# Two-layer hybrid trunk step: scan state terms issued ahead of an output step, and a re-planned hand-over from the expert stage to the next norm

## The chip, the cores and the metric

One core of one Trainium2 chip. The time is device time of one launch, in microseconds (us). The core has TensorE (PE, matmuls; PEld is its weight load), VectorE (DVE), ScalarE (ACT), GpSimd (POOL) and SyncE (SP, which here only issues DMAs). Each engine runs its own list of instructions in order, and waits on semaphores for the others. PSUM, into which PE writes, has eight banks of 128 x 512 fp32.

## The reference

384 tokens (128 of a prompt, 256 of a grid), width 1024, two layers, everything in fp32:

```
layer 0:  h = modulate(rmsnorm(x));  x += gate * ([ssd(h), hyena(h)] @ w_out)
layer 1:  h = modulate(rmsnorm(x));  x += gate * ([neighbourhood(h), latent_attention(h)] @ w_out)
each:     x += gate * moe(modulate(rmsnorm(x)))
end:      rmsnorm(x)
```

`ssd` is a chunked scan of 16 heads in both directions, chunks of 128 tokens:

```
y_diag = (cb * decay_in) @ xdt                    # inside the chunk
states = (B * exp(cs_end - cs)).T @ xdt           # what the chunk adds to the state
y_off  = (C @ entering_state) * exp(cs)           # what entered the chunk
y = y_diag + y_off
```

`moe` picks one of 4 groups and 2 of its 8 experts for each token, and sums the two experts' outputs by weight: `w1*expert1(h) + w2*expert2(h)`.

## The kernel before

Tokens lie in three tiles of 128: t=0 is the prompt, t=1 and 2 are the grid. Tiles by token are [128 tokens, 1024], handled in two halves h=0 and h=1 of 512 columns (`wide(h)`); transposed ones are `hT` [128 channels, 8, 384].

**The plan of banks.** Which PSUM bank every result uses is decided when the program is built. `bank_plan` lists all 484 results (jobs) in the order in which PE writes them, each with the engine that reads it out, and, for some, a bank by number. `bank_order` gives the others the next bank in a ring (`at`), which only jobs without a number move on. `open_bank`, at the start of each result, makes PE wait until the previous job in that bank has been read out (`took`). So a job that is given a number changes the bank, and thereby the wait, of every job without a number after it, up to the end of the program. PE works strictly in the order of the list.

**The scan** (`QUADS`: twelve steps, tile t times four groups q of four heads). At step n, PE first makes the decays of step n+1 ("E": two 128x512 matmuls), then the output "y" of step n, on a tile t>0 with the entered state's part `yoffs` as extra matmuls; every y of a tile t>0 waits for ("off",t,1,1), the last of the four products C @ state of that tile. DVE at step n makes the weights of step n+1 (`weigh`, `decay_product`, after ACT has taken the exponential of E), takes the output of step n, and then, at the steps of `OFF_AFTER`, scales the products into `yoffs` (`state_terms`). Steps 0 to 3 are tile 0, step 4 is the first of tile 1. Before, the products (1,1) come after the output of step 3.

**The end of an expert stage.** The stage runs 2 experts of 64 slots at a time, with the weights streaming in. The outputs of all but the last pair go to memory at `outs_d` and come back by token in `yg[t]` [128, 2 choices, 1024]: SP issues `row_loads`, tile 0 by halves, after the last store. The last pair's outputs do not go through memory: they are in `ob`, taken from PSUM by ACT (first half, `take_down`) and DVE (second half). For each t, h PE makes `last` = diag(w1) @ yg[t][:,0] + pick_slot @ ob, which adds the first choice and the last pair's rows. DVE's `combine` adds the second choice (L2669), multiplies by the gate rows `gff` (L2673), and POOL (tiles 0 and 1, L2941) or DVE (tile 2, L2676) adds the result to the residual `xR`. ACT's `measure` sums squares, DVE's `root` inverts, ACT and DVE scale the two halves (`xn`), and PE transposes them (`scaled`, L917), from where ACT and DVE write `hT` (`take_scaled`, L1772 and L2213). The latent projections `lat` of layer 1 follow, tile 0 first (`first_tile`), then `kr` (four row groups, L1579) and `qk`. The same code ends layer 1, but with the final norm, which needs no transposes.

**The output projection of layer 1** (`second_outward`): for t=1, 2 PE makes `odout` (t,0), then transposes tile t-1 of the next norm (("xn","ffn1",t-1,h)), then `odout` (t,1). `odout` (1,0) and (1,1) have banks 2 and 3 by number; the transposes take theirs from the ring. DVE's `add_gated` reads an `odout` out in two instructions (L2226, L2227).

## Time and profile before

| | us |
|---|---|
| median of 3 runs | 1292.66 (1292.32 to 1295.64) |
| the profiled execution's own time | 1294.83 |
| its span (first to last instruction) | 1293.0 |
| PE / DVE / ACT / POOL busy | 1203.5 / 455.5 / 323.5 / 228.8 |
| scan, steps -1 to 11 | about 166 to 234 |
| expert stage of layer 0 | about 578 to 812 |
| norm, projections, attention of layer 1 | about 812 to 986 |
| output projection and routing of layer 1 | about 986 to 1054 |
| expert stage of layer 1 and its end | about 1054 to 1293 |

Times of rows are microseconds from the start of the span, durations in microseconds; what stands in square brackets is how long the engine had been idle before, and what ended it. Lines L... are those of the kernel before; L913 is PE's helper for every matmul, L917 for every transpose. A 128x512 fp32 matmul is two records. A wait that names an engine which had long been done was ended by something else, often a DMA.

### The profile page before, as it was taken

Reading aid. Unit: us, or ns where it says so; the run is one execution under the profiler, and the core shown is the slowest. Engines: PE = TensorE matmul, PEld = TensorE weight load, DVE = VectorE, ACT = ScalarE, POOL = GpSimd, SP = SyncE. Lnnn points to the kernel's source line nnn. Section 1 sums busy time; section 2 is a strip of 40 time slices with the busy share of each in tenths; the row PEclk is TensorE's granted clock in tenths of the full one; section 3 lists DMA queues with packets and bytes.
Section 4 is the critical chain, followed back from the end, with each engine's and each line's share of the span. In section 5 each row is a group of like instructions: output and inputs, shape, how many; then the busy total and the mean of one; then the engine's idle time right before and its main releaser. Section 6 shows DMA issues by size and latency. Waiting matters only on the chain.

```text
span 1293.0 us, 16813 instructions
## 1 busy us (share of the span) xinstructions
PE 1203.5 (93%) x6474; PEld 676.4 (52%) x6474; DVE 455.5 (35%) x961; ACT 323.5 (25%) x829; POOL 228.8 (18%) x279
## 2 busy tenths in 40 slices
PE   4999998999999999989999878899999989999787
PEld 2455654555455555466555443755455576555443
DVE  1443078643237861152111112323374261111114
ACT  4213365301022300141111112414253331111112
POOL 1000053200033420111212111345010011212101
PEclk9999999999999999999999999899999999999999
DMA  9997830476850019439999998953330879999995
GB/s 342 336 387 274 315 108 1 165 278 244 327 178 1 22 44 387 177 120 394 419 418 418 420 421 355 371 83 50 138 110 1 325 262 419 419 419 420 421 420 207
DMA packets 94515, 343.14 MB, mean 265 GB/s; under 512 B 12734, under 2 KB 16532, under 8 KB 69617
## 3 DMA queue, kind: packets, MB, share of 16 engines
q1 hardware_dynamic: 73680, 309.47, 61.0%
q0 software_dynamic: 13872, 25.78, 7.3%
q10 hardware_dynamic: 6897, 6.97, 1.5%
q8 instruction: 46, 0.75, 0.2%
q14 instruction: 20, 0.16, 0.0%
HBM read 340.35 MB, written 28.43 MB: 285 GB/s over the span
## 4 chain that ended last, share of the span: by engine, by line
PE 75%; DMA 14%; DVE 4%; POOL 3%; issue 2%; ACT 2%; SPq 0%; DVEq 0%; ACTq 0%; POOLq 0%
PE bank L913 66%; PE bank L917 5%; DMA arena<-in_moe_w_down_dram 5%; DMA ring<-in_moe_w_down_dram 4%; DMA ring<-in_moe_w_up_dram 3%; PE bank L944 3%; DMA ring<-in_w_ada_dram 1%; PE bank L990 1%; PE bank L1664 1%; POOL ring L2848 1%; POOL hT L2851 1%; POOL arena L2851 1%; DMA arena<-in_hy_freq_dram 0%; DVE arena L2669 0%; POOL arena L2804 0%
## 5 line engine op out<-in xcount | busy, mean ns | idle before, releaser
L913 PE MATMUL bank<-ring,arena 128*64 128x256 f32 (+3 forms) x2592 | 422.5, 429 | 34.9 <-DMA ring<-in_moe_w_up_dram 12.2
L913 PEld LDWEIGHTS bank<-ring,arena 128*64 128x64 f32 (+1 forms) x2592 | 213.1, 143 | 215.6 <-issue 111.4
L913 PE MATMUL bank<-hT,ring 128*128 128x384 f32 (+2 forms) x928 | 295.6, 476 | 1.7 <-DVE hT L2256 1.7
L913 PEld LDWEIGHTS bank<-hT,ring 128*128 128x128 f32 x928 | 173.1, 193 | 120.6 <-issue 18.1
L913 PE MATMUL bank<-arena 128*64 128x256 f32 (+7 forms) x858 | 130.6, 396 | 6.7 <-DVE arena L2339 2.9
L2635 DVE TENSOR_TENSOR hT<-hT,bank 128x256 f32<-128x256 f32 x32 | 13.5, 421 | 242.4 <-ACT hT L2006 242.4
L913 PEld LDWEIGHTS bank<-arena 128*64 128x64 f32 (+3 forms) x858 | 62.2, 144 | 57.1 <-issue 35.0
L2006 ACT ACTIVATE hT<-bank 128x256 f32<-128x256 f32 x32 | 12.3, 384 | 231.2 <-PE bank L913 231.2
L917 PEld LDWEIGHTS bank<-cst,hT 128*128 128x128 f32 x368 | 46.7, 190 | 38.7 <-issue 34.5
L2640 DVE COPY arena<-bank 128x512 f32<-128x512 f32 x32 | 22.1, 691 | 121.2 <-PE bank L913 101.6
L913 PE MATMUL bank<-ring,hT 128*128 128x512 f32 x144 | 63.0, 594 | 0.0
L917 PE MATMUL bank<-cst,hT 128*128 128x128 f32 x368 | 59.5, 294 | 2.9 <-DVE hT L2635 2.2
L2910 POOL COPY scr<-arena 128x1 int32 x28 | 5.1, 182 | 265.2 <-ACT arena L2017 156.3
L2017 ACT ACTIVATE arena<-bank 128x512 f32<-128x512 f32 x32 | 19.1, 597 | 118.8 <-PE bank L913 101.9
L917 PE MATMUL bank<-cst,arena 128*128 128x128 f32 (+2 forms) x214 | 30.4, 287 | 16.1 <-DMA cst<-in_k_cst_dram 9.8
L2804 POOL TENSOR_TENSOR arena<-arena,scr 128x512 f32<-128x512 f32 x12 | 18.5, 1538 | 150.9 <-DVE arena L2315 138.1
L913 PEld LDWEIGHTS bank<-ring,hT 128*128 128x128 f32 x144 | 27.0, 190 | 31.8 <-issue 31.7
L2893 POOL DMA_INDIRECT hT<-rows,scr x32 | 32.8, 1024 | 54.6 <-PE bank L917 22.1
L913 PE MATMUL bank<-arena,cst 128*128 128x512 f32 (+2 forms) x84 | 41.0, 605 | 1.5 <-DVE arena L2669 1.2
L917 PEld LDWEIGHTS bank<-cst,arena 128*128 128x128 f32 (+2 forms) x214 | 26.3, 149 | 27.6 <-issue 10.4
L2402 DVE TENSOR_SCALAR arena<-arena,par 128x385 f32<-128x385 f32 x24 | 11.6, 482 | 81.7 <-ACT arena L1907 81.7
L913 PE MATMUL bank<-arena,ring 128*128 128x128 f32 (+2 forms) x256 | 38.3, 307 | 1.8 <-POOL ring L2848 1.3
(335 smaller groups left out, 1218.9 us busy)
## 6 DMA issues: line engine op xcount, KB each, us to landing
ring<-in_moe_w_up_dram SPq DMA_DIRECT2D x28, 2048.0 KB, 21.0
ring<-in_moe_w_down_dram SPq DMA_DIRECT2D x26, 2048.0 KB, 18.4
ring<-in_w_ada_dram SPq DMA_DIRECT2D x24, 2048.0 KB, 15.9
ring<-in_moe_w_gate_dram SPq DMA_DIRECT2D x24, 2048.0 KB, 21.1
ring<-in_ev_w_in_dram SPq DMA_DIRECT2D x10, 2048.0 KB, 11.5
arena<-in_moe_w_gate_dram SPq DMA_DIRECT2D x8, 2048.0 KB, 13.2
arena<-in_moe_w_down_dram SPq DMA_DIRECT2D x6, 2048.0 KB, 22.3
ring<-in_ev_w_out_dram SPq DMA_DIRECT2D x4, 2048.0 KB, 16.7
```

The costliest lines, as they stand in the source:

```text
L913: return nc.tensor.matmul(out, lhsT, rhs, start=start, stop=stop_, skip_group_check=True)
L917: return nc.tensor.transpose(out, in_, ident[0:n, 0:n])
L944: last = nc.tensor.matmul(ps[32 * g:32 * g + 32, :], conds[l][:, k, at:at + 32], w[:, k, :], start=b == first and k < 4, stop=(l, b) in AD ...
L990: last = nc.tensor.matmul(ps[32 * q:32 * q + 32, :], conds[0][:, k, 22 - 2 * j:54 - 2 * j], w[:, k, :], start=j == 0 and k < 4, stop=j == ...
L1664: nc.tensor.matmul(ps[a][:, 0:nk], qrT[rp, r, q0:q0 + P], krT[rp, keys], start=False, stop=True, tile_position=(j * ROPE, 0), skip_group_c ...
L2017: A_(ob[:, 0:512], banks[5][:, :], ACT.Copy).then_inc(s["d_act"], 1)
L2635: TT(hid[:, b, :], sg[:, b, :], banks[2 + b][:, HID:2 * HID], mult).then_inc(s["hid"], 1)
L2640: COPY(ob[:, 512:1024], banks[6][:, :]).then_inc(s["d_dve"], 1)
L2804: nc.gpsimd.tensor_tensor(m2, cbb[:, q // 2, :].unsqueeze(1).to_broadcast([P, 4, P]), dts[:, 1, t, hs].unsqueeze(2).to_broadcast([P, 4, P] ...
L2848: nc.gpsimd.tensor_tensor(y1, y1, yadd[(3 * turn - 3 + i) % 2], ALU.add).then_inc(S("spec"), 1)
L2851: nc.gpsimd.tensor_tensor(at, at, decay[b][:, s + t, :], ALU.mult).then_inc(S("pq"), 1)
L2893: nc.gpsimd.indirect_dma_start(xs[:, b, :], None, rows_d[l], bass.IndirectOffsetOnAxis(ap=at, axis=0), bounds_check=T - 1, oob_is_err=False)\
```

## The change

Four edits:

1. Scan: the products (1,1) and their scaling move ahead of the output of step 3, on PE and on DVE.
2. End of the expert stage, tile 0: ACT multiplies `yg[0][:,0]` by w1 in place, ahead of its `take_down` of the last pair. PE's `last` for t=0 is then `pick_slot @ ob` alone; DVE adds the first choice to the second from SBUF, then adds `last` in an instruction of its own. The addition to `xR` of (2,0) moves from DVE to POOL.
3. Bank plan: the six transposes of `mix1` and `lat` 0 to 2 and `kr` get banks by number. Ten jobs leave the ring, so what follows without a number lies two banks further back.
4. Routing: two semaphores become one (both exponentials wait for both differences).

```
-OFF_AFTER = {1: (1, 0), 3: (1, 1), 5: (2, 0), 6: (2, 1)}
+OFF_AFTER = {1: (1, 0), 5: (2, 0), 6: (2, 1)}
+OFF_AHEAD = {3: (1, 1)}
@@ bank_plan
-        scaled("mix1", t)
+        scaled("mix1", t, own=((0, 1), (5, 6), (3, 4))[t])
-        job(("lat", c) if c < 3 else ("kr",), "act", ("od", 3) if c == 3 else None)
+        job(("lat", c) if c < 3 else ("kr",), "act", ("od", 3) if c == 3 else None, (0, 1, 2, 7)[c])
@@ PE, scan (and the same in DVE's loop, ahead of full(dve, "y", t, q))
+                    if step in OFF_AHEAD:
+                        state_terms(*OFF_AHEAD[step])
                     outputs(step, t, q)
@@ PE, end of the expert stage
-                        pe.wait_ge(S("yg0%d" % h if t == 0 else "yg%d" % t), 16 * (l + 1))
-                        if t == 1:
-                            pe.wait_ge(s[("d_act", "d_dve")[h]], 2 * r)
-                        mm(ps[:, :], diag0[:, t, :], yg[t][:, 0, wide(h)], True, False)
+                        if t:
+                            pe.wait_ge(S("yg%d" % t), 16 * (l + 1))
+                            if t == 1:
+                                pe.wait_ge(s[("d_act", "d_dve")[h]], 2 * r)
+                            mm(ps[:, :], diag0[:, t, :], yg[t][:, 0, wide(h)], True, False)
                         pe.wait_ge(s[("d_act", "d_dve")[h]], 2 * r)
-                        mm(ps[:, :], pick_slot[:, t, :], ob[:, wide(h)], False, True).then_inc(done, 1)
+                        mm(ps[:, :], pick_slot[:, t, :], ob[:, wide(h)], t == 0, True).then_inc(done, 1)
@@ ACT
                 take_hidden(n, 1)
+                for h in range(2):
+                    act.wait_ge(S("yg0%d" % h), 16 * (l + 1))
+                    A_(yg[0][:, 0, wide(h)], yg[0][:, 0, wide(h)], ACT.Copy, scale=ysw[:, 0:1]).then_inc(S("first_choice"), 1)
                 take_down(n, 1, 16 * r)
@@ DVE, combine(t, h)
+                    if t == 0:
+                        dve.wait_ge(S("yg0%d" % h), 16 * (l + 1))
+                        dve.wait_ge(S("first_choice"), 2 * l + h + 1)
+                        link(STT(out=y, in0=y, scalar=ysw[:, NT + t:NT + t + 1], in1=yg[0][:, 0, wide(h)], op0=mult, op1=add))
+                        full(dve, "last", l, t, h)
+                        take(TT(y, y, bank("last", l, t, h), add))
-                    if t == 2:
+                    if (t, h) == (2, 1):
                         TT(xR[:, t, wide(h)], xR[:, t, wide(h)], y, add).then_inc(S("xup2"), 1)
@@ POOL
-                for t in range(2):
-                    for h in range(2):
+                for t, h in ((0, 0), (0, 1), (1, 0), (1, 1), (2, 0)):
```

How the instructions stand. DVE's list in the scan, at steps 3 and 4, before: L2346 is `decay_product`, L2362 and L2365 take an output, L2335 and L2339 are `state_terms`, L2321 and L2323 `weigh`.

```order
L2346 TENSOR_TENSOR arena<-arena 128x512 [waits m2_used,act_took]
L2362 SCALAR_TENSOR_TENSOR bank<-arena,par,bank 128x128 [waits pe_done]
L2362 SCALAR_TENSOR_TENSOR bank<-arena,par,bank 128x128
L2365 TENSOR_TENSOR arena<-arena,bank 128x2x128 [waits dve_chain]
L2335 TENSOR_TENSOR bank<-bank,scr 128x512 [waits pe_done,dve_took]
L2339 TENSOR_TENSOR arena<-arena,bank 128x512 [waits dve_chain]
L2335 TENSOR_TENSOR bank<-bank,scr 128x512 [waits pe_done]
L2339 TENSOR_TENSOR arena<-arena,bank 128x512 [waits dve_chain]
L2321 TENSOR_TENSOR rstd<-arena,scr 128x512
```

The same place of the changed kernel, whose line numbers are 9 to 11 higher there.

```order
L2355 TENSOR_TENSOR arena<-arena 128x512 [waits m2_used,act_took]
L2344 TENSOR_TENSOR bank<-bank,scr 128x512 [waits pe_done,dve_took]
L2348 TENSOR_TENSOR arena<-arena,bank 128x512 [waits dve_chain]
L2344 TENSOR_TENSOR bank<-bank,scr 128x512 [waits pe_done]
L2348 TENSOR_TENSOR arena<-arena,bank 128x512 [waits dve_chain]
L2373 SCALAR_TENSOR_TENSOR bank<-arena,par,bank 128x128 [waits pe_done]
L2373 SCALAR_TENSOR_TENSOR bank<-arena,par,bank 128x128
L2376 TENSOR_TENSOR arena<-arena,bank 128x2x128 [waits dve_chain]
L2330 TENSOR_TENSOR rstd<-arena,scr 128x512
```

The four instructions of the state terms have moved ahead of the three that take the output of step 3; what comes before and after stands where it stood.

PE's list in the output projection of layer 1, before: the end of `odout` (1,0), the transposes of tile 0 in two halves of four (L917), the start of `odout` (1,1). `turn_took`, `act_took` and `dve_took` are waits for a bank that another engine has to read out; `xn0` and `xn1` are the transposes' inputs.

```order
L913 MATMUL bank<-ring,hT 128x512 [waits act_took]
L917 MATMUL bank<-cst,arena 128x128 [waits xn0,turn_took]
L917 MATMUL bank<-cst,arena 128x128 x3
L917 MATMUL bank<-cst,arena 128x128 [waits xn1,dve_took]
L917 MATMUL bank<-cst,arena 128x128 x3
L913 MATMUL bank<-ring,hT 128x512 [waits act_took]
L913 MATMUL bank<-ring,hT 128x512 x6
```

The same place of the changed kernel, where L917 is the helper for matmuls and L921 that for transposes.

```order
L917 MATMUL bank<-ring,hT 128x512 [waits act_took]
L921 MATMUL bank<-cst,arena 128x128 [waits xn0,dve_took]
L921 MATMUL bank<-cst,arena 128x128 x3
L921 MATMUL bank<-cst,arena 128x128 [waits xn1,act_took]
L921 MATMUL bank<-cst,arena 128x128 x3
L917 MATMUL bank<-ring,hT 128x512 [waits dve_took]
L917 MATMUL bank<-ring,hT 128x512 x6
```

No instruction has moved, but the waits have: by the plan the transposes of tile 0 go to banks 2 and 3 where they went to 4 and 5. Bank 2 held `odout` (1,0), so the first transpose waits for DVE to read that out; bank 3 is the one of `odout` (1,1), which now waits for DVE to read out the second half's transposes.

ACT's list at the end of the expert stage, in the changed kernel: L2018 is `take_hidden`, L2023 `take_down` of the last pair.

```order
L2018 ACTIVATE arena<-bank 128x256 [waits down_done0,ht_done0]
L2046 ACTIVATE arena<-arena,scr 128x512 [waits yg00]
L2046 ACTIVATE arena<-arena,scr 128x512 [waits yg01]
L2022 REGISTER_ALU [waits down_done0]
L2023 ACTIVATE arena<-bank 128x512 [waits stored0_0]
```

Before, the two L2046 were not there; `yg00` and `yg01` are the landings of the two halves of `yg[0]`.

## Rows read from the trace of the kernel before

**Rows 1.** The chain that ended last: start, us, what.
```profile
202.05 19.98 PE bank L913 x100
...
1011.00 13.74 PE bank L913 x32
```

**Rows 2.** Timeline of the scan, steps 3 to 5: start, us, engine, line, out<-in, count.
```profile
198.18 0.61 DVE L2362 SCALAR_TENSOR_TENSOR bank<-arena,par,bank 128x128 f32<-128x128 f32 x2
...
199.16 0.69 DVE L2335 TENSOR_TENSOR bank<-bank,scr 128x512 f32<-128x512 f32 x1
...
202.05 0.44 PE L913 MATMUL bank<-arena 128*64 128x128 f32 x4 [2.93 <-DVE arena L2339]
...
203.07 3.51 PE L913 MATMUL bank<-arena,cst 128*128 128x512 f32 x4
...
207.25 0.81 DVE L2346 TENSOR_TENSOR arena<-arena 128x512 f32<-128x512 f32 x1 [0.92 <-ACT arena L1894]
...
208.47 0.61 DVE L2362 SCALAR_TENSOR_TENSOR bank<-arena,par,bank 128x128 f32<-128x128 f32 x2 [0.41 <-PE bank L913]
```

**Rows 3.** Stretches: us, busy of PE, PEld, DVE, ACT, POOL, granted clock, DMA, GB/s.
```profile
43.00:46.40 3.40, 1.89 (x12) 1.53 (x11) 1.66 (x6) 1.32 (x4) 0.78 (x1) 1.00 1.05 387
46.40:49.80 3.40, 3.40 (x6) 1.69 (x6) 0.04 (x1) 1.58 (x5) 1.00 (x2) 0.50 1.05 386
...
203.39:206.80 3.41, 3.41 (x5) 1.35 (x4) 2.88 (x6) 0.18 (x1) 1.86 (x2) 0.50 0.00 0
```

**Rows 4.** Timeline of the end of layer 0's expert stage.
```profile
800.04 0.60 ACT L2017 ACTIVATE arena<-bank 128x512 f32<-128x512 f32 x1 [3.87 <-PE bank L913]
...
804.71 1.10 PE L913 MATMUL bank<-arena,cst 128*128 128x512 f32 x2 [1.16 <-DVE arena L2669]
...
806.76 0.75 DVE L2669 SCALAR_TENSOR_TENSOR arena<-arena,scr,bank 128x512 f32<-128x512 f32 x1 [1.64 <-PE bank L913]
...
812.99 0.69 DVE L2676 TENSOR_TENSOR xR<-xR,arena 128x512 f32<-128x512 f32 x1
...
815.11 3.68 PE L917 MATMUL bank<-cst,arena 128*128 128x128 f32 x16 [3.29 <-DVE arena L2673]
...
817.12 1.36 DVE L2213 TENSOR_SCALAR hT<-bank,gmod,mod 128x128 f32<-128x128 f32 x4 [0.74 <-PE bank L917]
...
818.59 5.05 PE L913 MATMUL bank<-hT,ring 128*128 128x128 f32 x32
```

**Rows 5.** DMAs from 785 us: issues, KB each, median us to landing.
```profile
arena<-expert_rows SPq DMA_DIRECT2D x2, 512.0 KB, 3.9
```

**Rows 6.** Issue of these loads (ns min/median/max, first and last start us).
```profile
L869 SPq DMA_DIRECT2D arena<-expert_rows x2: 371/422/472, 795.8 to 796.2; - x2
```

**Rows 7.** Timeline at `kr` and the first `qk`.
```profile
838.02 5.43 PE L913 MATMUL bank<-hT,ring 128*128 128x384 f32 x16
838.16 0.49 ACT L2063 ACTIVATE arena<-bank 128x384 f32<-128x384 f32 x1 [0.97 <-PE bank L1579]
```

**Rows 8.** Timeline of layer 1's output projection, tile 1.
```profile
1009.97 1.04 PE L917 MATMUL bank<-cst,arena 128*128 128x128 f32 x8
...
1010.84 13.90 PE L913 MATMUL bank<-ring,hT 128*128 128x512 f32 x32
1010.90 0.69 DVE L2227 TENSOR_TENSOR xR<-xR,bank 128x512 f32<-128x512 f32 x1
...
1011.51 1.36 DVE L2213 TENSOR_SCALAR hT<-bank,gmod,mod 128x128 f32<-128x128 f32 x4
```

**Rows 9.** Timeline of the last microseconds.
```profile
1283.34 0.69 DVE L2676 TENSOR_TENSOR xR<-xR,arena 128x512 f32<-128x512 f32 x1
...
1286.24 2.72 DVE L2760 SCALAR_TENSOR_TENSOR xR<-xR,small,bank 128x512 f32<-128x512 f32 x4
```

**Rows 10.** Timeline of two `weigh` products in the scan.
```profile
180.97 2.41 DVE L2321 TENSOR_TENSOR arena<-arena,scr 128x512 f32<-128x512 f32 x1
...
189.78 0.68 DVE L2321 TENSOR_TENSOR rstd<-arena,scr 128x512 f32<-128x512 f32 x1
```

More of the change, by code:

```diff
@@ L176, in bank_plan @@
                 job(("cb", t + 1), "dve")
+            if step in OFF_AHEAD:
+                for g in range(2):
+                    job(("off", *OFF_AHEAD[step], g), "dve")
             job(("y", t, q), "dve")
@@ L1184, in _ @@
                         chunk_scores(t + 1)
+                    if step in OFF_AHEAD:
+                        state_terms(*OFF_AHEAD[step])
                     outputs(step, t, q)
@@ L1987, in moe @@
                 A_(scr[:, 510:511], eps[:, 0:1], ACT.Exp)
-                act.wait_ge(S("gl"), l + 1)
+                act.wait_ge(S("gl"), 2 * l + 2)
                 A_(rsc_g, rsc_g, ACT.Exp).then_inc(S("ge"), 1)
-                act.wait_ge(S("el"), l + 1)
-                A_(rsc_e, rsc_e, ACT.Exp).then_inc(S("ee"), 1)
+                A_(rsc_e, rsc_e, ACT.Exp).then_inc(S("ge"), 1)
                 A_(spare, eps[:, 0:1], ACT.Silu)
@@ L2030, in moe @@
                 n = 2 * r - 1
-                for t in range(NT):
+                for t in range(1, NT):
                     A_(diag0[:, t, :], ident, ACT.Copy, scale=ysw[:, t:t + 1])
@@ L2042, in measure @@
                     for h in range(2):
-                        act.wait_ge(S("xup2") if t == 2 else S("xup"), 2 * l + h + 1 if t == 2 else 4 * l + 2 * t + h + 1)
+                        act.wait_ge(S("xup2") if (t, h) == (2, 1) else S("xup"), l + 1 if (t, h) == (2, 1) else 5 * l + 2 * t + h + 1)
                         squares(t, h)
@@ L2358, in _ @@
                     decay_product(step + 1, *QUADS[step + 1])
+                if step in OFF_AHEAD:
+                    state_terms(*OFF_AHEAD[step])
                 full(dve, "y", t, q)
@@ L2571, in moe @@
                 TT(rsc_g.rearrange("p (t g) -> p t g", t=NT), gl, over(gm_, NG), sub).then_inc(S("gl"), 1)
-                TT(rsc_e, m2_, m1, sub).then_inc(S("el"), 1)
+                TT(rsc_e, m2_, m1, sub).then_inc(S("gl"), 1)
                 full(dve, "pos", l)
@@ L2609, in moe @@
                 one_hot(slice(CAP, T))
-                dve.wait_ge(S("ge"), l + 1)
+                dve.wait_ge(S("ge"), 2 * l + 2)
                 link(RED(gs_, rsc_g.rearrange("p (t g) -> p t g", t=NT), AX_X, add))
-                dve.wait_ge(S("ee"), l + 1)
                 link(TS(w_, rsc_e, 1.0, None, add))
@@ L2666, in combine @@
                     y = yg[t][:, 1, wide(h)]
-                    full(dve, "last", l, t, h)
-                    dve.wait_ge(S("yg0%d" % h if t == 0 else "yg%d" % t), 16 * (l + 1))
-                    take(STT(out=y, in0=y, scalar=ysw[:, NT + t:NT + t + 1], in1=bank("last", l, t, h), op0=mult, op1=add))
+                    if t == 0:
[4 more added lines that the diff above has]
+                        take(TT(y, y, bank("last", l, t, h), add))
+                    else:
+                        full(dve, "last", l, t, h)
+                        dve.wait_ge(S("yg%d" % t), 16 * (l + 1))
+                        take(STT(out=y, in0=y, scalar=ysw[:, NT + t:NT + t + 1], in1=bank("last", l, t, h), op0=mult, op1=add))
                     took(dve, "last", l, t, h)
@@ L2937, in moe @@
                 store(0)
-                for t in range(2):
-                    for h in range(2):
-                        pool.wait_ge(S("weighed"), 2 * NT * l + 2 * t + h + 1)
-                        nc.gpsimd.tensor_tensor(xR[:, t, wide(h)], xR[:, t, wide(h)], yg[t][:, 1, wide(h)], ALU.add)\
-                            .then_inc(S("xup"), 1)
+                for t, h in ((0, 0), (0, 1), (1, 0), (1, 1), (2, 0)):
+                    pool.wait_ge(S("weighed"), 2 * NT * l + 2 * t + h + 1)
+                    nc.gpsimd.tensor_tensor(xR[:, t, wide(h)], xR[:, t, wide(h)], yg[t][:, 1, wide(h)], ALU.add)\
+                        .then_inc(S("xup"), 1)
             moe(0)
-            pool.wait_ge(S("xup2"), 2)
+            pool.wait_ge(S("xup"), 5)
+            pool.wait_ge(S("xup2"), 1)
             dma(kctok.rearrange("p (h c) -> p h c", h=AH), A["cache_na_k"][0, 0].rearrange("h t c -> t h c")).then_inc(S("nactx_in"), 16)
```

## The prediction

> **What bounds the kernel now.** I read the chain that ended last first. It says where a microsecond counts: PE is on it nearly without a gap from the scan to the expert stage of layer 0, and again through the projections of layer 1; two of its pieces are [rows 1], one just behind the moved state terms, one in the output projection of layer 1. Inside the expert stages the chain is mostly weight DMAs, but their stream starts only with the first gather of the stage, so whatever comes before a stage moves it as a whole. Hence each place of the change counts by what ends last there, and the places add up. Second, the timeline around each place: who waited, for how long, and for whom [rows 2, 4, 7 to 9]. Third, the stretches with the granted clock, because PE idles at the places of the change [rows 3]. Last, the plan of banks, before and now, job by job: it is the only part of the change that reaches beyond its own place.
>
> **Scan, first edit.** PE waited 2.93 us for the products (1,1) before the output of step 4, and started that at 202.05 [rows 2]. DVE took the output of step 3 first (198.18), and began the state terms at 199.16: 0.98 us. These now swap, so the products are ready 0.98 us sooner, at about 200.95, and PE starts at 201.1. DVE itself ends the pair when it did, so all its later work stays until it waits: 0.92 for the exponential of E (207.25), and 0.41 for PE's output (208.47), both because PE was late [rows 2]. The lower end is therefore 0.98 us, since PE is the chain from 202.05 on [rows 1]. The upper end comes from the clock: behind the wait it was granted 0.50, the lower of the two levels, 1.2 GHz, over 203.39 to 206.80 [rows 3], and the four records of E took 3.51 us [rows 2], half of which (1.75) is the low clock's. If PE's shorter wait (about 2.0 us) leaves the clock at 2.4 GHz, the gain is 0.98 + 1.75 = 2.7. If it falls at the same moment as now, PE has done a microsecond more of E before it falls, and about 1.7 is gained. I take 2.0. On PE the products change places with the output of step 3, which nobody is waiting for; their banks (0 and 1 for 1 and 2) were read out earlier, so no wait is added: zero, and the same for the semaphore edit of the routing, where the second difference is made right behind the first: zero.
>
> **End of layer 0's expert stage.** PE idled 3.29 us before the first transposes at 815.11 [rows 4], because their bank was that of the last gate row, free only with the last `combine`. By the new plan the transposes of tile 0 can go at about 812. But this is not what ends last: `hT` of tile 0 is written by ACT and DVE after they have scaled tile 1, which hangs on DVE's `root` behind `combine` (2,1). DVE ended that at 817.12 + 1.36 = 818.48, and PE's projections began at 818.59 [rows 4]. What moves `root` is one addition to `xR` (L2676, 0.69 us) that goes from DVE to POOL [rows 4]; with its gap, 0.7. The 0.74 that DVE then waited for PE's transposes can go as well: between 0.7 and 1.4. ACT's own chain, scaling of tile 1 and then four read-outs, follows `root` directly and allows little more than the 0.7; I take 1.0.
>
> What I cost at nothing here: ACT now waits for both halves of `yg[0]` ahead of its last `take_down`. They are issued at 795.8 and 796.2 [rows 6] and land 3.9 later [rows 5], 799.7 and 800.1; a 128x512 ACTIVATE is 0.60 [rows 4]; so `take_down`, which started at 800.04, starts at 800.7 to 801.2, and PE's `last` of tile 0 is as much later. Behind it PE needs tile 1 of `yg`: it sat idle 1.16 us before 804.71 although the DVE instruction named had long ended, which is that landing [rows 4]. With two 128x512 matmuls gone on top, PE has more than 2 us to spare. DVE gets one more addition per half (0.69 each, as L2676), and had 1.64 us of idle time before 806.76 [rows 4]. I expect tile 1 to start at most 0.1 to 0.2 late.
>
> **`kr` to `qk`.** The first `qk` had a bank that was long free. Now it has bank 7, that of `kr`, the job just before it. PE started `qk` at 838.02; ACT read `kr` out from 838.16 to 838.65 [rows 7]. PE waits until then: +0.7, on the chain, with nothing to hide it (lower end 0.6, upper 0.8).
>
> **Output projection of layer 1.** This is the largest term, and lies 195 us behind the edit. The ten jobs that got numbers moved the ring, and the transposes of tile 0 now fall on banks 2 and 3, the numbers of `odout` (1,0) and (1,1). PE finished `odout` (1,0) and went on to the transposes without a gap; now the first waits until DVE has added that output, 1010.90 + 0.69 = 1011.59 [rows 8]. The eight take 1.04 [rows 8]: 1012.7. DVE reads the second half out in 1.36 [rows 8]: about 1014.15, and only then may `odout` (1,1) start, which started at 1010.84. That is 3.4 us, and PE is the chain there [rows 1, 8]. Lower end 3.2 (tighter hand-overs), upper 3.6.
>
> The two new waits, 1.7 and 1.5 us with one microsecond of transposes between, come within 4.4 us. The clock has fallen after less: in 43.00 to 46.40 PE was busy 1.89 of 3.40 us, and the next stretch was granted 0.50 [rows 3]. A low stretch of 3.4 us costs half its length on a PE-bound piece: +1.7. In a run in which the clock does not fall it is zero; I take 1.7, as the wait is longer than the one in that row.
>
> **End of layer 1.** The same `combine` ends the kernel. DVE alone sets the last microseconds: L2676 of (2,0), 0.69 us, stands before the `root` and the final products at 1286.24 [rows 9]. It goes to POOL: -0.7, less about 0.1 for the later start of tile 1: -0.6. Lower end -0.3, upper -0.7.
>
> **The sum.** -2.0 - 1.0 + 0.7 + 3.4 + 1.7 - 0.6 = +2.2 us against the profiled execution's own 1294.83 (span 1293.0, 1.83 around it), so about 1297.0 for a profiled one. That execution lies 2.2 above the median of the three runs; the terms are differences and carry over: 1292.66 + 2.2 = 1294.9.
>
> **The port that DVE and POOL share.** A `weigh` product, both of whose inputs lie in SBUF, took 0.68 us, and 2.41 where POOL ran a tensor operation [rows 10]; the additions with a PSUM input at the expert stage's end show nothing of the kind. The new DVE instruction that adds the first choice to the second has two SBUF inputs, and that of (0,1) becomes ready at the moment when POOL gets (0,0). If DVE is first by a hair, nothing happens, as in my sum; if POOL is, up to 2.41 - 0.68 = 1.7 us are lost, at both ends.
> The Trainium skill ("SBUF — State Buffer", section "Who interferes with whom") says this as a rule: a VectorE instruction with two SBUF inputs and a GpSimd one that reads SBUF exclude each other for the whole instruction, and the order of issue decides who waits. By that rule, the trace agrees [rows 10], and the instruction that is in question is the one this change adds.
>
> **The rivals.**
> - The stall without the clock. As forecast, but the clock stays up behind the output projection: 1294.9 - 1.7 = 1293.2. For it: the 3.3 us are broken by transposes. Against: the row quoted.
> - The waits on banks cost nothing, because they end sooner than I read them: no +3.4, +1.7, +0.7, which gives 1289.1; with the scan's gain at its upper end 1288.4. For it: the order shows waits only, and DVE is idle before both. Against: each start and end is a row, and PE has nothing else to do in its list.
> - The scan's gain doesn't appear: the edit swaps two jobs, and DVE's total is unchanged. Then 1294.9 + 2.0 = 1296.9. For it: DVE's list ends the pair at the same time. Against: DVE waited twice behind it for PE [rows 2].
> - Slower: the shared port. At (0,1) POOL's addition starts first, and DVE's new instruction waits 1.3 to 1.7 us at the end of both expert stages; tile 1 then starts late on DVE, which has no idle time left. It decides from about 0.3 us of loss on. 1294.9 + 2 x 1.45 = 1297.8.
>
> **How the numbers follow.** Forecast 1294.9: 0.44. Stall without the clock, 1293.2: 0.26. Waits cost nothing, 1289.1: 0.11. No gain in the scan, 1296.9: 0.09. Shared port, 1297.8: 0.10. Bounds of the unknown terms around the forecast: scan 0.98 to 2.7, norm 0.7 to 1.4, together about 1.5 to each side. What a measurement of this kernel can tell from no change is 0.3%, 3.9 us: below 1288.8 or above 1296.5. Below lies half of the third case (0.05); above, most of the last two with the upper edge of the first, 0.17; within, 0.78. The range for 8 in 10 leaves out the third case's lower half and the top of the last: 1290.3 to 1297.6.
>
> **What would show it.** In the profile of the changed kernel: the idle time of PE before the output of step 4 is near 2.0 us and not 2.9. The first transposes after layer 0's experts start near 812, but PE's projections only a microsecond earlier than now, relative to the stage. PE idles 0.7 us before the first `qk`. In the output projection of layer 1 PE idles about 1.7 us before the transposes, on DVE's L2227 of before, and about 1.5 behind them, on DVE's read-out; the granted clock falls behind that. DVE's first-choice instruction of (0,1) takes 0.75 us. The prediction is wrong if these two idle times in the output projection are missing, if ACT's `take_down` delays tile 1 by more than half a microsecond, or if the new DVE instruction shows over a microsecond.

## The result, and the profile after

| | before | after |
|---|---|---|
| median, us (runs) | 1291.82 (20) | 1297.49 (20) |
| lowest to highest | 1288.79 to 1295.64 | 1294.49 to 1303.89 |
| ratio, 95% interval | 1 | 1.0041 [1.0031, 1.0050] |
| profiled execution, us | 1294.83 | 1297.41 |
| its span, us; mean granted clock | 1293.0; 0.993 | 1295.6; 0.993 |

The change made the kernel slower by 0.41%, 5.3 us. The time lies in the predicted range, at its upper edge, 2.6 us over the predicted one. The change itself was forecast at +2.2 us, and the interval of the measured one is 4.0 to 6.5. A second measurement of the changed kernel, among the experiments, gave 1.0038.

How far the changed kernel's profiled execution is ahead or behind at six marks shows where the time went. In front of the scan's step 4 it is 2.36 ahead (202.05 against 199.69), but 1.24 of that is older than the change: the low-clock stretch of 46.4 to 49.8 [rows 3] is missing from this execution. At the last `take_hidden` of layer 0 it is 2.51 ahead (795.78 against 793.27), at the first projections behind layer 0's experts 2.57 (818.59 against 816.02). At the start of layer 1's expert stage it is 1.96 behind (1050.32 against 1052.28): of the 4.5 us between, 3.35 are the two waits on banks in the output projection, 0.70 is the wait at `qk`, and the rest is mostly the low-clock stretch at the start of the projections, of which PE runs through 3.5 us of its work here and 2.6 before. At the last `take_hidden` it is 1.54 behind, at the final products 2.63 (1286.24 against 1288.87): the kernel's end lost another 1.1.

The scan: start, us, engine, line, out<-in, count, idle time before. PE waits 1.71 where it waited 2.93 [rows 2], and E behind it takes 1.98 for 3.51:
```profile
198.85 0.69 DVE L2348 TENSOR_TENSOR arena<-arena,bank 128x512 f32<-128x512 f32 x1
199.46 0.61 DVE L2373 SCALAR_TENSOR_TENSOR bank<-arena,par,bank 128x128 f32<-128x128 f32 x2
...
199.69 0.44 PE L917 MATMUL bank<-arena 128*64 128x128 f32 x4 [1.71 <-DVE arena L2348]
...
200.71 1.98 PE L917 MATMUL bank<-arena,cst 128*128 128x512 f32 x4
```

The first `qk` behind `kr`: PE now waits for ACT's read-out of `kr` (835.93 + 0.49), where it had started ahead of it [rows 7]:
```profile
835.93 0.49 ACT L2072 ACTIVATE arena<-bank 128x384 f32<-128x384 f32 x1 [0.97 <-PE bank L1586]
...
836.56 3.79 PE L917 MATMUL bank<-hT,ring 128*128 128x384 f32 x11 [0.70 <-ACT arena L2072]
```

Layer 1's output projection, where PE had no gap [rows 8]. The transposes wait for DVE's addition of the first output, the second product for the read-out of the transposes:
```profile
1009.42 0.69 DVE L2236 TENSOR_TENSOR xR<-xR,bank 128x512 f32<-128x512 f32 x1
...
1010.16 1.09 PE L921 MATMUL bank<-cst,arena 128*128 128x128 f32 x8 [1.51 <-DVE xR L2236]
...
1011.29 1.37 DVE L2222 TENSOR_SCALAR hT<-bank,gmod,mod 128x128 f32<-128x128 f32 x4 [1.19 <-PE bank L921]
...
1012.71 14.00 PE L917 MATMUL bank<-ring,hT 128*128 128x512 f32 x32 [1.46 <-DVE hT L2222]
```

The end of layer 0's expert stage, ACT, PE, DVE and POOL together:
```profile
797.77 0.72 ACT L2046 ACTIVATE arena<-arena,scr 128x512 f32<-128x512 f32 x1 [0.78 <-DMA arena<-expert_rows]
798.40 0.58 ACT L2023 ACTIVATE arena<-bank 128x512 f32<-128x512 f32 x1
...
799.12 1.96 PE L917 MATMUL bank<-arena 128*128 128x512 f32 x4 [1.71 <-ACT arena L2023]
...
800.32 0.69 DVE L2682 TENSOR_TENSOR arena<-arena,bank 128x512 f32<-128x512 f32 x1 [1.44 <-PE bank L917]
...
801.77 1.86 DVE L2680 SCALAR_TENSOR_TENSOR arena<-arena,scr 128x512 f32<-128x512 f32 x1
...
801.82 1.26 POOL L2957 TENSOR_TENSOR xR<-xR,arena 128x512 f32<-128x512 f32 x1 [13.16 <-DVE arena L2690]
...
805.10 0.75 DVE L2686 SCALAR_TENSOR_TENSOR arena<-arena,scr,bank 128x512 f32<-128x512 f32 x1
```
Two things are to be seen. `take_down` (L2023) starts 5.13 us after `take_hidden` (793.27), where it was 4.26 (795.78 to 800.04 [rows 4]), since it stands behind the scaling of a half that had only just landed. And DVE's new sum of (0,1), L2680, lasted 1.86 us, beside a POOL addition that started 0.05 us later. DVE has no gap from 800.32 on, so both delays reach tile 1.

The chain of that stretch says the same: before, it ran through PE's products here; now it runs through the landing of the first choice, ACT, one product of PE and then DVE alone:
```profile
793.38 4.37 DMA arena<-expert_rows
...
797.77 0.04 ACT arena L2046
...
798.40 0.58 ACT arena L2023
...
801.77 1.87 DVE arena L2680
```

The last microseconds, to be held against [rows 9]; the addition of (2,0) has gone, but all begins later than before:
```profile
1288.07 0.69 DVE L2693 TENSOR_TENSOR xR<-xR,arena 128x512 f32<-128x512 f32 x1
...
1288.87 2.72 DVE L2777 SCALAR_TENSOR_TENSOR xR<-xR,small,bank 128x512 f32<-128x512 f32 x4
```

### The profile page after: what moved, and what is told of

Its sections match the earlier page's. It is cut to its first block, busy times and chain, and to the rows that moved or that the text cites. A ratio compares the mean times of both kernels' runs of the same rounds, so it can differ in the third digit from the quotient of the medians.

```text
span 1295.6 us, 16806 instructions
## 1 busy us (share of the span) xinstructions
PE 1198.7 (93%) x6466; PEld 674.3 (52%) x6466; DVE 458.7 (35%) x963; ACT 325.5 (25%) x831; POOL 231.9 (18%) x281
## 4 chain that ended last, share of the span: by engine, by line
PE 69%; DMA 17%; DVE 5%; issue 4%; POOL 3%; ACT 2%; SPq 0%; DVEq 0%; POOLq 0%; ACTq 0%
PE bank L917 61%; DMA ring<-in_moe_w_down_dram 7%; PE bank L921 5%; DMA ring<-in_moe_w_up_dram 3%; PE bank L948 2%; DMA expert_rows<-arena,scr 2%; DMA ring<-in_ev_w_in_dram 2%; DMA ring<-in_w_ada_dram 1%; DMA arena<-expert_rows 1%; PE bank L1671 1%; DVE arena L2690 1%; POOL ring L2865 1%; POOL hT L2868 1%; POOL arena L2868 1%; DVE arena L2686 0%
## 5 line engine op out<-in xcount | busy, mean ns | idle before, releaser
L917 PE MATMUL bank<-ring,arena 128*64 128x256 f32 (+3 forms) x2592 | 422.5, 429 | 34.5 <-DMA ring<-in_moe_w_up_dram 12.3
L917 PEld LDWEIGHTS bank<-ring,arena 128*64 128x64 f32 (+1 forms) x2592 | 213.1, 143 | 215.2 <-issue 111.3
L917 PE MATMUL bank<-hT,ring 128*128 128x384 f32 (+2 forms) x928 | 294.0, 474 | 3.4 <-DVE hT L2265 1.8
L917 PEld LDWEIGHTS bank<-hT,ring 128*128 128x128 f32 x928 | 172.6, 193 | 120.7 <-issue 16.2
L917 PE MATMUL bank<-arena 128*64 128x256 f32 (+7 forms) x858 | 130.4, 396 | 8.5 <-ACT arena L2023 3.3
L917 PEld LDWEIGHTS bank<-arena 128*64 128x64 f32 (+3 forms) x858 | 62.1, 144 | 59.5 <-issue 38.7
L921 PEld LDWEIGHTS bank<-cst,hT 128*128 128x128 f32 x368 | 46.8, 190 | 38.8 <-issue 34.2
L917 PE MATMUL bank<-ring,hT 128*128 128x512 f32 x144 | 63.1, 594 | 1.5 <-DVE hT L2222 1.5
L921 PE MATMUL bank<-cst,hT 128*128 128x128 f32 x368 | 59.7, 295 | 2.9 <-DVE hT L2645 2.2
L921 PE MATMUL bank<-cst,arena 128*128 128x128 f32 (+2 forms) x214 | 29.6, 280 | 19.1 <-DMA cst<-in_k_cst_dram 9.7
L2023 ACT ACTIVATE arena<-bank 128x512 f32<-128x512 f32 x32 | 19.1, 596 | 110.9 <-PE bank L917 93.8
L917 PEld LDWEIGHTS bank<-ring,hT 128*128 128x128 f32 x144 | 27.0, 190 | 33.5 <-issue 31.7
L921 PEld LDWEIGHTS bank<-cst,arena 128*128 128x128 f32 (+2 forms) x214 | 25.2, 145 | 30.7 <-issue 15.4
L917 PE MATMUL bank<-arena,ring 128*128 128x128 f32 (+2 forms) x256 | 38.3, 307 | 1.8 <-POOL ring L2865 1.3
L2916 POOL DMA_INDIRECT expert_rows<-arena,scr x30 | 30.8, 1026 | 41.6 <-POOL scr L2927 24.2
```

The costliest lines, as they stand in the source:

```text
L917: return nc.tensor.matmul(out, lhsT, rhs, start=start, stop=stop_, skip_group_check=True)
L921: return nc.tensor.transpose(out, in_, ident[0:n, 0:n])
L2023: A_(ob[:, 0:512], banks[5][:, :], ACT.Copy).then_inc(s["d_act"], 1)
L2916: nc.gpsimd.indirect_dma_start(outs_d[l], bass.IndirectOffsetOnAxis(ap=idxc[:, 2 + b:3 + b], axis=0), ob, None, bounds_check=2 * T - 1, oo ...
```

## The experiments

Each ratio is against the kernel before, on the same chip. The experiments ran in groups (1 to 4; then 5 to 8; then 9 with the second run of 8; then the second run of 5), each group on one chip. One kernel run in two groups gave 1.0021 and 1.0042 (8), so a difference of 0.002 between groups shows nothing by itself.

**1. The scan alone.** The kernel before, with edit 1:
```
-OFF_AFTER = {1: (1, 0), 3: (1, 1), 5: (2, 0), 6: (2, 1)}
+OFF_AFTER = {1: (1, 0), 5: (2, 0), 6: (2, 1)}
+OFF_AHEAD = {3: (1, 1)}
```


> The kernel before with the first edit alone (state terms (1,1) ahead of the output of step 3). Theory: PE's wait before the output of step 4 falls from 2.93 to about 1.7 us and the whole gains 1.0 to 2.7 us, 1.6 most likely, ratio 0.9988. Rival (the scan's gain doesn't appear because DVE's list ends the pair when it did): ratio 1.000, and the distance from the output of step 4 to the first gather is longer by what PE's wait is shorter.

Measured: 1291.48, ratio 0.9984 [0.9973, 0.9995], -2.1 us. PE's wait was 1.71 and E took 1.98, as in the changed kernel:
```profile
200.93 0.44 PE L917 MATMUL bank<-arena 128*64 128x128 f32 x4 [1.71 <-DVE arena L2345]
...
201.95 1.98 PE L917 MATMUL bank<-arena,cst 128*128 128x512 f32 x4
```
The scan's gain is real; the rival without it falls, if narrowly (its 1.000 is just outside the interval).

**2. The bank numbers alone.**
```
-        scaled("mix1", t)
+        scaled("mix1", t, own=((0, 1), (5, 6), (3, 4))[t])
...
-        job(("lat", c) if c < 3 else ("kr",), "act", ("od", 3) if c == 3 else None)
+        job(("lat", c) if c < 3 else ("kr",), "act", ("od", 3) if c == 3 else None, (0, 1, 2, 7)[c])
```


> The kernel before with the new bank numbers alone. Theory: PE waits 0.7 us before the first qk, and 1.5 + 1.5 us around the transposes in layer 1's output projection, +4.1 us; the transposes behind layer 0's experts give back 0.4 to 0.7; together +3.5, ratio 1.0027, and up to 1.7 more where the clock falls behind the waits. Rival (the ring costs nothing, the loss of the whole change lies in the ends of the expert stages): ratio 0.9995 or less.

Measured: 1298.10, ratio 1.0031 [1.0018, 1.0044], +4.0 us. It shows the changed kernel's two waits to the hundredth:
```profile
1011.84 1.09 PE L917 MATMUL bank<-cst,arena 128*128 128x128 f32 x8 [1.51 <-DVE xR L2227]
1014.39 1.99 PE L913 MATMUL bank<-ring,hT 128*128 128x512 f32 x4 [1.46 <-DVE hT L2213]
```
So numbers written for the end of layer 0, acting 195 us later, cost 4.0 us [2.3, 5.7] by themselves, which is the larger part of the loss.

**3. The end of the expert stage alone** (first choice weighed by ACT, (2,0) added by POOL, the routing semaphore):
```
+                for h in range(2):
+                    act.wait_ge(S("yg0%d" % h), 16 * (l + 1))
+                    A_(yg[0][:, 0, wide(h)], yg[0][:, 0, wide(h)], ACT.Copy, scale=ysw[:, 0:1]).then_inc(S("first_choice"), 1)
                 take_down(n, 1, 16 * r)
```


> The kernel before with the second edit alone (ACT weighs tile 0's first choice, POOL adds (2,0)), and the routing's semaphore. Theory: DVE's new instruction at (0,1) takes 1.86 us for 0.75 at both ends, and ACT's take_down starts about 1 us late, so the addition that went to POOL is more than lost: +0.3 to +0.6 at the end of layer 0's stage and +1.1 at that of layer 1's, +1.5 us, ratio 1.0012. Rival (the first choice's new way is hidden, only the moved addition counts): -1.3 us, ratio 0.999.

Measured: 1293.62, ratio 1.0007 [0.9995, 1.0019]: no gain, and the rival's 0.999 is outside. The profile surprised me. All four of DVE's new sums took 0.75, and POOL's first addition paid in their place, at both ends (here layer 1's):
```profile
1275.17 1.83 POOL L2957 TENSOR_TENSOR xR<-xR,arena 128x512 f32<-128x512 f32 x1 [13.40 <-DVE arena L2690]
```

**4. The changed kernel with the ring set forward** by two banks at the first `qk`, so that `qk` leaves `kr`'s bank and the output projection gets free ones:
```
     for i, (_, _, _, bank) in enumerate(PLAN):
+        if i == JOB[("qk", 0)]:
+            at = (at + 2) % 8
```


> The changed kernel with the ring set forward by two banks at the first qk, so that every job behind it has the bank it had before. Theory: the waits at qk and in layer 1's output projection go, 4.1 us and the clock's share with them: 4 to 5.5 us below the changed kernel, +0.0 to +1.3 against the kernel before, ratio 1.0003. Rival (these waits are not what costs): ratio 1.003 or more against the kernel before, as the changed kernel.

Measured: 1293.10, ratio 1.0005 [0.9993, 1.0017]. Both waits are gone from its profile, and with them 3.6 thousandths of the changed kernel's 4.1: the plan costs 4.7 us by this pair, give or take 2.0. That the waits cost more than the 4.05 us that they last can't be told from it.

**5. The same without the path of the first choice**, run twice. Tile 0 is weighed on PE again; POOL keeps the addition of (2,0):
```
-                for h in range(2):
-                    act.wait_ge(S("yg0%d" % h), 16 * (l + 1))
-                    A_(yg[0][:, 0, wide(h)], ...).then_inc(S("first_choice"), 1)
...
-                        link(STT(out=y, in0=y, scalar=..., in1=yg[0][:, 0, wide(h)], op0=mult, op1=add))
```


> The scan's edit, the bank numbers of tile 0, 1 and 2 with the ring set forward by two banks at qk (so that neither kr to qk nor the output rows of layer 1 wait), and POOL's addition of (2,0); the path of the first choice is that of the kernel before (diagonal product on PE, one addition on DVE), so ScalarE's take_down of the last group isn't behind two scalings. Theory (parts add up; the first-choice path costs about 1 us at each exit through the port and the late take_down): scan -2.0, exit of layer 0 -0.7 to -1.0, exit of layer 1 -0.3 to 0: about 3 us below the kernel before, ratio 0.9978, and 3.5 us below the run that differs from it in the first-choice path alone (1.0005). Rival (the first-choice path is worth what it was said to be worth, and what the run of the parts lost was something else): ratio 0.9995 or above.

> The variant without the path of the first choice and with the ring set forward by two banks at qk, once more (scan's edit, bank numbers of the last norm's tiles, GpSimd's addition of (2,0)). Theory (the gain of 0.998 is this kernel's, -2.0 for the scan and about -0.5 at each exit): ratio 0.997 to 0.9985. Rival (the call in which it ran was low as a whole, as the heated kernel's 1.0021 there against 1.0042 in the next call hints): 0.9995 to 1.000.

Measured: 1290.57, ratio 0.9980 [0.9969, 0.9992], and on another chip 1290.43, 0.9984 [0.9972, 0.9995]. This version beats both kernels, by 2.1 to 2.6 us the one before. In its first profile ACT's `take_down` comes 4.26 after `take_hidden` (792.33), and DVE's (0,1) is a sum with a PSUM operand, which took 0.75 although it started 0.22 us behind a POOL addition:
```profile
796.59 0.60 ACT L2024 ACTIVATE arena<-bank 128x512 f32<-128x512 f32 x1 [3.87 <-PE bank L919]
...
799.98 1.26 POOL L2948 TENSOR_TENSOR xR<-xR,arena 128x512 f32<-128x512 f32 x1 [12.21 <-DVE arena L2681]
...
800.20 0.75 DVE L2677 SCALAR_TENSOR_TENSOR arena<-arena,scr,bank 128x512 f32<-128x512 f32 x1 [0.31 <-PE bank L919]
```

**6. Experiment 4, with POOL's first addition held back** until DVE has weighed (0,1):
```
-                    pool.wait_ge(S("weighed"), 2 * NT * l + 2 * t + h + 1)
+                    pool.wait_ge(S("weighed"), 2 * NT * l + max(2 * t + h, 1) + 1)
```


> The changed kernel with the ring set forward by two banks at qk, and GpSimd's addition of (0,0) waiting until VectorE has weighed (0,1) too, so that it no longer starts 0.05 us from VectorE's sum of two SBUF operands. Theory (the two share a port): that sum takes 0.75 us and GpSimd's addition 1.26 us at both exits, no instruction of either takes 1.83 or more; time 0.5 to 1 us below the same kernel without this wait (1.0005), ratio 0.9998. Rival (the long duration has another cause, or tile 1 sets the end of the exit): the 1.83 or 1.86 us stay, or go without a gain; ratio 1.0005 or above.

Measured: 1292.92, ratio 1.0001 [0.9988, 1.0013]. The long instructions are gone (the four sums average 0.747, no addition over 1.28), which confirms that the two instructions lengthen each other; but POOL starts later and runs four in a row (three stand in this window; with the fourth it is 4.96 us), and the time hardly follows:
```profile
803.00 3.73 POOL L2959 TENSOR_TENSOR xR<-xR,arena 128x512 f32<-128x512 f32 x3 [15.43 <-DVE arena L2692]
```
The exits of this profile are 20.02 at layer 0 and 18.67 at layer 1, against 20.25 and 18.27 in experiment 4. Between the theory's 0.9998 and the rival's 1.0005 the interval does not decide.

**7. Experiment 4, with `take_down` ahead of the two scalings:**
```
+                take_down(n, 1, 16 * r)
                 for h in range(2):
                     act.wait_ge(S("yg0%d" % h), 16 * (l + 1))
...
-                take_down(n, 1, 16 * r)
```


> The changed kernel with the ring set forward by two banks at qk, and ScalarE's last take_down ahead of the two scalings by the first choice's weight instead of behind them. Theory (the late take_down is part of what the exit of layer 0 lost): PE's last down product begins about 1.4 us earlier at both exits, VectorE's sum for tile 0 no earlier than before; net 0.5 us below the same kernel without it, ratio 1.0001. Rival (the scalings are on the path as much as take_down, so that the loss only changes place): ratio 1.0005 or above.

Measured: 1290.16, ratio 0.9981 [0.9966, 0.9995]. `take_down` came back to 4.25 after `take_hidden` (791.53 to 795.78), and DVE lost the port at both ends (1.86 each). The direction is the theory's; the size, 3 us below experiment 4, is more than the profiles show: 0.8 less at layer 0's end (20.25 to 19.46, DVE lost in both), 0.7 more at layer 1's (18.27, where POOL lost, to 18.94; the three changed exits there in which DVE lost took 19.34 on average). The two ran in different groups, so the size stays open. Within its own group it is 2 thousandths below experiment 6 and level with experiment 5 (0.9980), which does without the first choice's path altogether. So once `take_down` is not delayed, the medians show no loss from the rest of that path; a loss of up to 1.9 us could hide in their noise.

**8. The changed kernel with dummy products in the two waits** of the output projection, run twice:
```
+                        if (t, h) == (1, 0):
+                            took(pe, "mixed", len(TURNS) - 1)
+                            heat(banks[7], 3)
...
+                        if (t, h) == (1, 0):
+                            heat(banks[7], 3)
```


> The changed kernel with three dummy products of 128x256 on PE ahead of the first transposes of the output rows of layer 1 and three behind them, into a bank that nobody reads then, so that PE isn't idle in the two new waits (1.51 and 1.46 us). Theory (the waits alone cost, and the clock doesn't fall behind them): the same time as the changed kernel, ratio to the kernel before 1.004, or some tenths of a us above it. Rival (forecast's clock term: the granted clock falls behind these waits in most executions, for 1.7 us): 1 to 1.7 us below the changed kernel, ratio 1.003.

> The changed kernel with the dummy products in the two waits of layer 1's output rows once more, beside the changed kernel. Theory (the waits cost their length alone): within 0.001 of the changed kernel of the same call. Rival (the clock falls behind the waits in part of the executions): 0.001 to 0.002 below it.

Measured: 1295.38, ratio 1.0021 [1.0008, 1.0034], then 1298.23, 1.0042 [1.0029, 1.0055], beside 1.0038 for the changed kernel in that same group. The first run alone would have told for the rival; the paired one shows no gain. The products filled PE's idle time and did not move the next product:
```profile
1012.22 1.09 PE L921 MATMUL bank<-cst,arena 128*128 128x128 f32 x8 [0.22 <-DVE xR L2241]
1013.15 1.46 PE L917 MATMUL bank<-cst 128*128 128x256 f32 x6
1014.77 11.43 PE L917 MATMUL bank<-ring,hT 128*128 128x512 f32 x26 [0.16 <-DVE hT L2227]
```
Neither of its two profiles has a low clock there, but neither has the changed kernel's first, so this decides little. In the second group the mean granted clock was higher with the products (0.9940 over ten executions) than without them (0.9925 over eight), and the time was the same.

**9. The changed kernel without the path of the first choice** (the edit of experiment 5, the waits left in), **and the changed kernel again**, in one group:

> The changed kernel without the path of the first choice (tile 0 weighed by a diagonal product on PE, as before); the two waits of the output rows of layer 1 and that of qk behind kr are there, the ring isn't set forward. Theory (the parts add up: these waits cost 4.05 us, the scan gives 2.0, the exits 1.0 and 0.6): +0.4 us to the kernel before, ratio 1.0004, and 2.2 to 2.9 us below the changed kernel run beside it. Rival (the median charges the waits with more than their length, by a clock that falls behind them in executions that the profiles didn't catch): ratio 1.002.

> The changed kernel once more, beside its variants. Theory (sum of the segments of the profiles: +2.0 on the kernel before, or +1 where GpSimd and not VectorE pays at both exits): ratio 1.001 to 1.003. Rival (its first figure, 1.0041, is right, and more than the segments show is lost in executions that aren't profiled): 1.0035 or above.

Measured: 1296.04, ratio 1.0024 [1.0013, 1.0036], and 1298.33, 1.0038 [1.0025, 1.0052]. The first is outside the theory's 1.0004 and fits the rival's 1.002. The second is at the rival's 1.0035, but its interval still holds the theory's 1.003, so it does not decide. Both profiles show a stretch that adds to the length of the waits. In the changed kernel's second one (stretch, busy of PE, PEld, DVE, ACT, POOL, granted clock, DMA, GB/s):
```profile
1006.50:1010.00 3.50, 1.52 (x9) 1.15 (x10) 1.83 (x5) 2.41 (x7) 0.00 (x0) 1.00 1.02 431
1010.00:1013.50 3.50, 3.50 (x5) 1.33 (x4) 0.00 (x0) 0.00 (x0) 0.00 (x0) 0.52 1.01 419
```
and the product behind the second wait, 14.00 in the profile after, took
```profile
1009.57 15.70 PE L917 MATMUL bank<-ring,hT 128*128 128x512 f32 x32 [1.46 <-DVE hT L2222]
```
1.70 more. The kernel without the first choice has the same 15.70 at 1010.17. The same stretches of the first profile after:
```profile
1006.50:1010.00 3.50, 2.15 (x5) 0.60 (x4) 1.28 (x2) 0.00 (x0) 0.00 (x0) 1.00 1.00 421
1010.00:1013.50 3.50, 1.88 (x10) 1.34 (x11) 1.47 (x5) 2.41 (x7) 0.00 (x0) 1.00 1.00 424
```
So behind these two waits the clock went to the lower of its levels, 1.2 GHz, in two of four profiled executions that have them, and in none of the eight of kernels that don't have them. That this is what the medians of both kernels are charged with is not shown: over its twelve executions the kernel without the first choice had a mean granted clock of 0.9940, hardly below the 0.9943 of the kernel before beside it.

## Why the prediction was right, and where it was not

That the time fell into the range is in part luck. The forecast stood on the median of three runs, 1292.66, which was 0.84 above that of twenty, and the change was 5.3 us where 2.2 was forecast. The largest term, the two waits of the output projection, came as forecast; the exits of the expert stages did not.

The exits of the expert stages vary with the landing of the gathered rows, so I take means. In us from the last `take_hidden`: at layer 0 to ACT's scaling of tile 1, at layer 1 to ACT's last `root` instruction.

| | layer 0 | mean | layer 1 | mean |
|---|---|---|---|---|
| as before (before, exp. 1, 2) | 20.11, 19.56, 19.74 | 19.80 | 18.33, 18.50, 18.47 | 18.43 |
| (2,0) on POOL, no first choice (exp. 5 twice, 9) | 19.08, 18.40, 19.47 | 18.98 | 17.77, 18.07, 18.00 | 17.95 |
| changed exit (after twice, exp. 3, 4, 8 twice) | 20.15, 20.64, 20.04, 20.25, 19.37, 21.21 | 20.28 | 19.47, 19.45, 18.12, 18.27, 18.50, 19.09 | 18.82 |

| step of the prediction | forecast | measured |
|---|---|---|
| scan | -2.0 | -2.1 (exp. 1; interval -0.6 to -3.5) |
| norm behind layer 0's experts | -1.0 | +0.5 (20.28 - 19.80; up to the first projections +0.3) |
| `kr` to `qk` | +0.7 | +0.70 |
| output projection of layer 1 | +3.4 | +3.35 |
| clock behind it | +1.7 | +0.85 (1.70 in two of four) |
| end of layer 1 | -0.6 | +0.4 (18.82 - 18.43) |
| sum | +2.2 | +3.7 (+3.5 with the +0.3) |

**The plan's terms were right.** Both waits of the output projection and that of `qk` came at their places with the lengths read from [rows 7, 8]. DVE's addition ahead of the first wait was 1.48 ahead (1010.90 to 1009.42), the product behind the second 1.87 behind (1010.84 to 1012.71): 3.35 together. The rival in which these waits cost nothing falls with experiments 2 and 4.

**The scan was right in sum.** The forecast asked for an idle time near 2.0, and it was 1.71. The four records of E took 1.98 instead of 3.51 in the changed kernel and in experiment 1. Without the clock the swap is worth 1.1: from a mark ahead of it to the first product behind the scan it is 36.49 us in experiment 3, which has the old order and no low clock there, and 35.37 in experiment 1. With the low clock (before) it is 38.18, 1.7 more. The low-clock stretch is in two of the three profiles with the wait of 2.93 (before, exp. 2, not exp. 3) and in none of the eleven with 1.71. That speaks for a gain of the forecast's kind, 1.1 and in a part of the executions 1.7 more; three profiles are few for the size of that part.

**The clock's term was mis-sized**: it is 1.7 where it comes, but it came in two of four. Neither the forecast nor its rival without it is the whole. Half of it, 0.85, with the waits' 4.05 makes 4.9 us, and the medians charge the plan with 4.0 (exp. 2), 4.7 (exp. 4 against after).

**What failed is the step "What I cost at nothing here"**, and with it the terms of both exits. Moving the addition of (2,0) to POOL did what was forecast: it gives 0.8 and 0.5 (18.98 and 17.95 against 19.80 and 18.43), near the forecast's 1.0 and 0.6. At layer 0 the bank numbers count only behind that point: up to the first projections it is 1.1 (means 21.42 and 22.53 from `take_hidden`). But the first choice's path was said to be free, with tile 1 at most 0.2 late, and costs 1.3 and 0.9. Run side by side (9), it costs 1.4 thousandths, 1.8 us (0.4 to 3.3). Two of the prediction's own signs of being wrong came true. The new DVE instruction of (0,1) showed 1.86 us where anything over one was the sign. And DVE began tile 1 late by more than half a microsecond: in the changed kernel's two profiles 11.83 and 12.10 after `take_hidden` at layer 0 (10.98, 10.42 and 10.60 before and in experiments 1 and 2), 11.66 and 11.64 at layer 1 (9.75, 9.92, 9.88). It has two causes:
- `take_down` behind ACT's scalings. The delay itself was forecast, 0.7 to 1.2, and was 0.87 here (5.13 against 4.26); it follows the landing of the rows, and over the six profiles with the changed exit it was 0.9 to 1.9 at layer 0 and 0.3 to 0.8 at layer 1. That PE had over 2 us to spare did not help. The idle time of PE that I counted on stands behind tile 0; DVE's second sum for tile 0 now needs the late product first, and DVE then runs through to tile 1 without a gap. I had looked at PE's slack, where DVE's was what counted.
- The port. With the changed exit, DVE's sum of (0,1) and POOL's addition of (0,0) start 0.05 us apart, every time. In the fourteen such meetings of the seven profiles that have them, DVE paid in eight (1.86 for 0.75, POOL 1.26) and POOL in six (1.83, DVE 0.75). At layer 1 the exit took 19.34 where DVE paid (mean of 19.47, 19.45, 19.09) and 18.30 where POOL did (18.12, 18.27, 18.50): 1.0 apart.

Each cause alone, one profile each: with the late `take_down` and no collision (exp. 6) the exits are 1.0 and 0.7 longer than without the path (20.02 and 18.67 against 18.98 and 17.95), with the collision lost by DVE and `take_down` in its old place (exp. 7) 0.5 and 1.0.

The rival of the shared port thus happened, in about half of the executions and with 1.1 for the forecast's 1.3 to 1.7; the forecast gave it 0.10. Its time, 1297.8, is the nearest to the one measured, though most of the distance from before is the plan's. The Trainium skill ("SBUF — State Buffer", "Who interferes with whom") says that whoever issues first gets the shared pair and the other blocks for the whole instruction. The durations fit an exclusion: the two together last 1.86 to 1.88 us, close to the 2.01 of one after the other (0.75 + 1.26). That the first gets it is not what the records show: DVE's sum started first in each meeting and lost in eight.

**What stays open.** The measured terms sum to 3.7 (of single profiled executions, with a scatter of their own); the medians say 5.3 [4.0, 6.5] and 4.9 [3.2, 6.7]. The sum is inside one interval and below the other. The three parts run alone (1 to 3) add up to +2.2 thousandths, give or take 2.1, where the whole measured 4.1 and 3.8: the noise allows that they simply add, but doesn't show it. Part of the rest may be clock that falls elsewhere. The profiles show such stretches at seven other places, one to four per execution, and the mean granted clock of every execution is on record: 0.9925 for the changed kernel in the group of experiment 9 (eight executions), 0.9943 for the kernel before beside it (23). Among the 110 executions of the kernel before in the four groups, a thousandth less of clock went with 0.65 us more of time. By this estimate the difference of 0.0018 is worth 1.2 us, and 2.3 if PE were the limit wherever the clock is low, in place of the 0.85 above; the sum would then be about 4 to 5. But the two waits can't be the whole cause of the lower clock. Experiment 4, which doesn't have them, had 0.9928 beside 0.9949, and experiment 9, which has them, 0.9940 beside 0.9943. Why the clock differs so between these kernels stays open, and dummy products at one place gave no gain.

## What to carry to other kernels

When an edit pins numbers in a ring of buffers, follow the ring to the end of the program: the loss came 195 us behind the edit, and setting the ring forward by two took it back. When an operation is moved to an engine with idle time, ask which engine runs without a gap from there to the next point that counts; its slack, not that of the engine relieved, prices the move. And where two instructions start on one event and have been seen to lengthen each other, by a toss here (eight to six), the price belongs in the sum at half, not in a rival at a tenth.

## What the runs showed of the hardware

- A DVE instruction with two SBUF operands and a POOL addition, started 0.05 us apart: either 1.86 and 1.26 us, or 0.75 and 1.83. The same kernel shows both, even at its two exits in one execution (the changed kernel's second profile: POOL at layer 0, DVE at layer 1).
- Low-clock stretches of about 3.4 us come at different places in different executions of one kernel. Two waits of 1.51 and 1.46 us, with 1.09 of transposes between, were followed by one in two of four executions; filling them did not lower the time in the paired measurement.
- An idle time of PE of 2.93 us in the scan was followed by a low-clock stretch in two of three profiles, one of 1.71 us at the same place in none of eleven.
